# First attention: two raw-query buffers, an earlier transposition of modulation rows, an earlier piece of the output projection

**Profiler page.** One profiled execution on the slowest core, in us unless ns is written; L12 is line 12 of the kernel. 1 busy time (PEld: TensorE's weight loads), 2 busy tenths in 40 slices (PEclk: granted clock), 3 DMA queues, 4 the chain that ended last, 5 costly groups with the idle time before them and its releaser, 6 DMA issues.

```text
span 1592.4 us, 29430 instructions
## 1 busy us (share of the span) xinstructions
PE 1528.0 (96%) x11518; PEld 1391.3 (87%) x11518; DVE 1038.5 (65%) x2027; ACT 641.0 (40%) x1281; POOL 573.4 (36%) x354
## 2 busy tenths in 40 slices
PE   4999899999999999999889999997999999999997
PEld 2868866899999999999778888885989999999997
DVE  1559866558886778755835554455677877688744
ACT  3434355334552155522533333334254541255424
POOL 1124921124771066621312222223126750366410
PEclk8999999999999999999989999999999999999998
DMA  9784400232354423352254444443341345232521
GB/s 331 253 291 144 125 7 2 76 99 65 85 138 156 139 80 107 90 179 55 59 172 123 122 123 129 131 126 101 106 117 40 97 138 193 80 107 81 152 74 60
DMA packets 244454, 189.22 MB, mean 119 GB/s; under 512 B 12888, under 2 KB 228608, under 8 KB 240112
## 3 DMA queue, kind: packets, MB, share of 16 engines
q1 hardware_dynamic: 231520, 179.13, 37.5%
q10 hardware_dynamic: 12816, 8.44, 1.7%
HBM read 175.44 MB, written 8.50 MB: 116 GB/s over the span
## 4 chain that ended last, share of the span: by engine, by line
PE 85%; DVE 4%; ACT 4%; POOL 3%; issue 2%; DMA 2%; ACTq 0%; SPq 0%; DVEq 0%; POOLq 0%
PE lin L822 37%; PE lin L1342 27%; PE lin L839 5%; PE S L1118 1%; PE O L1167 1%; PE O L1236 1%; PE O L907 1%; PE T L1147 1%; POOL w_lo L2027 1%; PE S L1189 1%; PE S L995 1%; DMA ada_raw<-in_w_ada 1%; PE S L1037 1%; PE O L925 1%; PE T L1204 1%
## 5 line engine op out<-in xcount | busy, mean ns | idle before, releaser
L2027 POOL TENSOR_TENSOR w_lo<-w_raw,w_hi 128x1024 fp32r<-128x1024 f32 (+3 forms) x68 | 168.1, 2475 | 433.0 <-ACT w_hi L1502 433.0
L2123 POOL TENSOR_TENSOR w_lo<-ada_raw,w_hi 128x512 fp32r<-128x512 f32 x114 | 157.1, 1381 | 246.9 <-ACT w_hi L1789 246.9
L822 PE MATMUL lin<-act_hi,w_hi 128*128 128x288 f32 (+1 forms) x1088 | 168.8, 307 | 8.2 <-ACT w_hi L1502 2.1
L1502 ACT ACTIVATE w_hi<-w_raw 128x1024 fp32r<-128x1024 f32 (+2 forms) x110 | 124.6, 1134 | 120.7 <-PE lin L822 103.9
L822 PEld LDWEIGHTS lin<-act_hi,w_hi 128*128 128x128 f32 (+1 forms) x1088 | 153.5, 194 | 21.5 <-issue 13.1
L822 PE MATMUL lin<-act_hi,w_lo 128*128 128x288 f32 (+1 forms) x1088 | 168.7, 302 | 0.2
L822 PE MATMUL lin<-act_lo,w_hi 128*128 128x288 f32 (+1 forms) x1088 | 162.5, 299 | 0.0
L822 PEld LDWEIGHTS lin<-act_hi,w_lo 128*128 128x128 f32 (+1 forms) x1088 | 151.9, 190 | 7.3 <-issue 6.4
L822 PEld LDWEIGHTS lin<-act_lo,w_hi 128*128 128x128 f32 (+1 forms) x1088 | 150.5, 189 | 3.3 <-issue 2.9
L2123 POOL TENSOR_TENSOR w_lo<-s_tmp,w_hi 128x512 fp32r<-128x512 f32 x76 | 128.8, 1714 | 14.6 <-ACT w_hi L1792 14.6
L1342 PE MATMUL lin<-act_hi,w_hi 128*128 128x288 f32 x608 | 105.4, 295 | 0.0
(11 more groups left out here) (325 smaller groups left out, 3073.5 us busy)
## 6 DMA issues: line engine op xcount, KB each, us to landing
ada_raw<-in_w_ffn_in SPq DMA_DIRECT2D x76, 512.0 KB, 5.2
w_raw<-in_w_ffn_out SPq DMA_DIRECT2D x32, 704.0 KB, 5.6
ada_raw<-in_w_ada SPq DMA_DIRECT2D x20, 1024.0 KB, 7.8
ada_raw<-in_w_ada SPq DMA_DIRECT2D x32, 512.0 KB, 5.0
w_raw<-in_w_in_b SPq DMA_DIRECT2D x32, 512.0 KB, 4.2
w_raw<-in_w_in_a SPq DMA_DIRECT2D x16, 512.0 KB, 5.2
ada_qo<-in_w_ada SPq DMA_DIRECT2D x8, 1024.0 KB, 7.3
ada_raw<-in_w_ada_final SPq DMA_DIRECT2D x16, 512.0 KB, 5.6
```

The costliest lines, as they stand in the source:

```text
L822: last = nc.tensor.matmul(lin_u(u)[0:m, tok], w, (lo if p == 2 else hi)[:, at(t) if at else t, tok], start=(p == 0 and t == 0), stop=(p == ...
L1502: A(w_hi[:, u % 2, 0:n], w_raw[:, u % 2, 0:n], ACT.Copy).then_inc(whi_done, 1)
L2027: TT(w_lo[:, u % 2, 0:n], w_raw[:, u % 2, 0:n], w_hi[:, u % 2, 0:n].bitcast(F32), ALU.subtract)\
L2123: TT(ring(w_lo, q), raw, ring(w_hi, q).bitcast(F32), ALU.subtract).then_inc(ws_lo_p, 1)
```

**Starting point.**

- time, median of 3 runs (lowest to highest): 1595.14 us (1594.86 to 1595.45)
- profiled execution, its time and its span: 1594.22 us, 1592.4 us
- TensorE matmul busy: 1528.0 us, 96%
- VectorE busy: 1038.5 us, 65%
- ScalarE busy: 641.0 us, 40%
- GpSimd busy: 573.4 us, 36%
- share of TensorE in the chain that ended last: 85%
- mean granted TensorE clock: 0.981

**Task.**

```python
def dsa_mixer(h, pos, w_in, w_out, past):
    q, k, v, qi, ki, wi = split_cols(h @ w_in, A_WIDTHS)
    q = rope(q.reshape(b, t, N_HEADS_A, HEAD_DIM), pos)
    k = rope(k.reshape(b, t, N_KV_A, HEAD_DIM), pos)
    ...
    def block(qp, qb, qib, wib):
        rel = jax.nn.relu(jnp.einsum('bqhd,bsd->bqhs', qib, ki_all).astype(jnp.float32))
        score = jnp.einsum('bqhs,bqh->bqs', rel, wib.astype(jnp.float32))
        ...
        _, idx = lax.top_k(score, topk)
        ...
        p = jax.nn.softmax(logit, axis=-1).astype(v_sel.dtype)
        o = jnp.einsum('bqgrk,bqkgd->bqgrd', p, v_sel)
        return o.reshape(b, nq, N_HEADS_A * HEAD_DIM)

    o = sweep_queries(block, pos, q, qi, wi)
    return o @ w_out, (k, v, ki)
```

**Modification.** The last two query units get raw buffers of their own, raw_late, laid over the memory of kout and kiout, so ScalarE's copies of these units wait for no rotation but once for the six sends of the key and value outputs. The DMAs into permb, which stays double-buffered, wait for the rotation themselves. The transposition of the third block of modulation rows moves from after the last query projection to before the first scores. In unit 30 of the loop the first four steps of the output projection move ahead of that unit's transposes.

```diff
+        raw_late = sb("raw_late", [P, 2, TOK], scope=b)
...
+        def rope_raw(u):
+
+            late = u - (U_Q + PAIRS - 2)
+            return raw_late[:, late, :] if late >= 0 else rawb[:, rope_of(u) % 2, :]
...
                 par = rope_of(u) % 2
+                if u >= U_Q + PAIRS - 2:
+                    sp.wait_ge(rope_done, rope_of(u) - 1)
                 blocks, n = perm_blocks(u)
                 for dst, src in blocks:
-                    sp.dma_start(permb[dst:dst + n, par, :], rawb[src:src + n, par, :]).then_inc(perm_in[par], 16)
+                    sp.dma_start(permb[dst:dst + n, par, :], rope_raw(u)[src:src + n, :]).then_inc(perm_in[par], 16)
...
+            ada_transpose(2, T_ADA2)
             pe.wait_ge(kdup_done, 2)
             s_wait(0)
             sa_unit(0)
...
             lin_part(U_Q + PAIRS - 1, 2, KT, P, act_hi, act_lo)
-            ada_transpose(2, T_ADA2)
             pe.wait_ge(lin_free[(U_OA - 1) % 2], free_count(U_OA - 1))
...
                     sa_unit(n + 2)
-                ta_unit(n)
                 if n == 4 * PAIRS - 2:
                     pe.wait_ge(max_done, 4 * PAIRS)
                     oa_early(0, 4)
+                ta_unit(n)
                 if n == 4 * PAIRS - 1:
...
                 act.wait_ge(mm_done, u + 1)
-                if r >= 2:
+                if u == U_Q + PAIRS - 2:
+                    act.wait_ge(out_sent, 16 * 6)
+                if r >= 2 and u < U_Q + PAIRS - 2:
                     act.wait_ge(rope_done, r - 1)
                 rows = 64 if u == U_KIW else P
-                last = A(rawb[0:rows, r % 2, :], lin_u(u)[0:rows, :], ACT.Copy)
+                last = A(rope_raw(u)[0:rows, :], lin_u(u)[0:rows, :], ACT.Copy)
...
-                raw, par = rawb[:, r % 2, :], permb[:, r % 2, :]
+                raw, par = rope_raw(u), permb[:, r % 2, :]
```

More of the change, by code:

```diff
@@ L355, in encoder_step @@
         b = ExitStack()
+        raw_late = sb("raw_late", [P, 2, TOK], scope=b)
+        b.close()
+        b = ExitStack()
         kc_in = sb("kc_in", [P, 2, NG, 2, HD], scope=b)
```

**Effect.** The edit hardly moved the run time (-0.3%).

The changed kernel took 1588.44 us (median of 7 runs, 1585.28 to 1589.24). Seven runs of the kernel before, three of them those of the first table, have a median of 1593.57 us. The ratio is 0.997 with a 95% interval of 0.996 to 0.9981: 4.8 us faster, between 3.0 and 6.4 (0.003 x 1593.57). The profiled executions have spans of 1592.4 us before and 1587.4 us after.

A forecast was written before the change was run, and what follows sets the result against it. TensorE, carrying most of the chain that ended last, was taken to wait for other engines at both ends of the first attention; 3.1 + 1.2 + 0.2 = 4.5 us gained gave 1590.6 us, range 1589.0 to 1592.6 at 8 in 10.

The forecast's parts named there:

- The main cause: At the attention's start, copies of the seventh and eighth raw queries wait for GpSimd's rotation; own buffers leave only the matmuls to await.
- the start: First attention units: the eighth query's copy starts near 193.7 us instead of 196.87, a gain of 3.1 us.
- the clock: Behind unit 30's gap: if the gap lowers the granted clock, about 1.1 us more returns; 0.2 us was counted.
- a loss behind the attention: Behind the attention: TensorE runs nearly without gaps, so the gain stays; no loss was counted.
- the base: Whole kernel: the level of the kernel before, 1595.14 us, from which the forecast took 4.5 us.
- ScalarE's first exponentials hang on VectorE's mask and don't move: First attention unit: ScalarE stays in its exponentials until about 193.7 us, whatever the earlier copies do.
- the transposes' move costs nothing: Before the first scores: 0.60 us of transposes moved ahead of the last projection cost nothing more.
- The gap at unit 30: End of the attention: TensorE idles 1.19 us before unit 30's transposes; eight matmuls moved into it hide 1.2 us.
- The way to a slower kernel: Tail up to 302 us: lower clock stays, costing 6 us or more, about 1597 us; slower was given 0.03.
- what is gained stays behind the attention: Behind the attention: TensorE runs nearly without gaps, so the whole 4.5 us gain stays.

**Why the prediction was partly wrong.**

**The main cause** of the measured 4.8 us was named rightly: ScalarE's copies of the last two raw queries no longer wait for GpSimd's rotation, so TensorE comes to the scores of the loop's third unit 3.5 us sooner. With the two buffers alone this lead was 3.6 us and the time fell by 2.9 us (ratio 0.9982, 0.9972 to 0.9991). With the pieces of the output projection alone moved ahead of unit 30's transposes the time fell by 1.8 us (0.9989, 0.998 to 0.9999). With only the transposes of the modulation rows moved the lead was 0. The forecast gain of 4.5 us lies inside the measured interval of 3.0 to 6.4, but that it came so near 4.8 is partly luck: the start and the clock were put too low, and a loss behind the attention at nothing.

**The step that failed is the base.** The forecast took 4.5 us off 1595.14 us, the median of three runs within 0.6 us, and made the range as if that level were known. Nineteen later runs of the kernel before go from 1590.68 to 1595.42 us with a median of 1593.26; the three lie at their upper end. 1593.26 less 4.5 us is 1588.8, already below the forecast's low end of 1589.0. Of the 2.2 us between the forecast 1590.6 and the measured 1588.44 the base makes 1.9; the difference was nearly as forecast.

**The start was under-sized**: 3.1 forecast, 3.5 measured. The step that ScalarE's first exponentials hang on VectorE's mask and don't move was wrong. In the kernel before ScalarE loaded the table for the exponential from 190.90 to 192.18 us, behind the seventh copy that waited for the rotation, and the first exponential came at 192.31, right behind the load. With the copy early the load runs at 186.37, and the exponentials start as soon as VectorE's maxima are there, 0.37 us sooner against an untouched copy nearby (8.81 instead of 9.18 us). With the seventh query's buffer alone it was 8.81 us too, with the eighth's alone 9.18. The Trainium skill, ScalarE: Activation LUTs, section What ACT_TABLE_LOAD costs, gives the load about 1283 ns; the trace agrees with 1.28 us.

**That the transposes' move costs nothing** was right, and it gains nothing either: with the buffers alone they stay in their old place and run under ScalarE's exponentials, and the lead is 3.6 us as well.

**The gap at unit 30**, where TensorE idled 1.19 us before transposes, was right in kind. Filling it with the eight moved matmuls is worth 1.06 us where 1.2 was forecast: without the gap it is 11.0 us from those transposes to the dense matmuls, with it 12.06 when the clock stays at its upper level (2.4 GHz, a granted 1.00).

**The clock was counted at 0.2 us**, and in the two profiled executions it gave 1.45 (13.51 against 12.06). Of six traces with that gap of 1.19 us three show the lower level (1.2 GHz, 0.50) behind it and three do not; of two without it neither does. If that is chance, half of 1.45, some 0.7 us, is the estimate for the change. But the three with the lower level are of kernels without a new buffer and the three others of kernels with one or two, so that it is chance is not shown; if the buffers bring it about, all of the 1.45 is the change's. The way to a slower kernel that was named, the lower clock through the rest of the tail, did not come: of the changed kernel's windows of 2 us from 282 to 304 none is below 1.00.

**That what is gained stays behind the attention was wrong in these traces by 1.0 us.** In the feed-forward block (FFN) the second pair of weight loads landed 0.6 us later after its issue than before, VectorE's add of it came behind a GpSimd instruction instead of ahead, and TensorE stood 0.76 us. The change is not needed for that: with the transposes alone, or with nothing but two waits added that are already met, the same 1.0 us was lost, on another chip. Whether its buffers make it more frequent is open. Six of eight traces lose it; the one profile of the kernel before was one of the two that do not.

So in the pair of traces 3.51 us of the start, 0.24 of a wait inside the loop that the profile of before shows and the one of after does not (with the two buffers alone it is gone as well), and 2.52 of the tail (1.06 and 1.45) make 6.3 us. 6.0 of it show at the dense matmuls, since the execution of after runs 0.28 us late at the start; behind the FFN 4.9 are left, and the spans differ by 5.0.

**What to carry to other kernels.**

Where two waits in a row hang on the same slow engine, cost them together: with the seventh query's buffer alone the second wait grew from 2.10 to 4.26 us and the start gained nothing. A wait also holds up what the same engine has behind it in its program, here a table load that then set the start of the exponentials. And a sum of a few us needs the spread of the kernel before, not only its median: take the range from how far its runs lie apart, and don't read a clock that fell in one profile as a cost of every run.

**What was not expected of the hardware.**

The granted clock fell behind short waits of TensorE in some executions and not in others. The wait of 2.0 us ahead of the second unit's scores, with the same instructions ahead of it, was followed by 1.00 in the kernel before and by 0.50 with the eighth query's buffer alone, which cost 1.5 us. With the transposes alone the wait ahead of the third unit's scores was 2.55 us and the clock behind it 0.50, and from those scores to unit 30 that kernel took 94.46 us instead of 91.47; with the seventh query's buffer alone, behind 4.26 us, it took 93.04. So a wait cost its length and, in these three traces, 1.5 to 3 us more.

An order that is open by 0.25 us, an add of VectorE ahead of or behind a subtraction of GpSimd, decided over 1.0 us of a pipeline that TensorE bounds. With the eighth query's buffer alone the add started 0.01 us behind (409.78 against 409.77), took 1.83 us instead of 0.70, and the 1.0 us was lost; with the projection pieces alone it started 0.05 us ahead, and nothing was.
